# Two expert tables side by side: one gather of 8 KB rows in the place of two of 4 KB rows

**Profile.** The page is one execution under the profiler, slowest core; times in us unless marked ns, Lnnn a source line. Parts: engine busy times, 40 slices in busy tenths (PEclk is TensorE's granted clock), DMA queues, the critical chain, the costliest instruction groups (busy, mean ns, idle before and its releaser), DMA issues.

```text
span 978.4 us, 9275 instructions; the slowest of 8 cores (956.6 to 978.4 us)
## 1 busy us (share of the span) xinstructions
PE 813.1 (83%) x3322; PEld 527.6 (54%) x3322; DVE 443.2 (45%) x873; ACT 282.9 (29%) x623; POOL 304.9 (31%) x320
## 2 busy tenths in 40 slices
PE   0489777999999999998887985884879889888993
PEld 0157666888865887664455734562334334334441
DVE  0945665423134313374567222278683334334442
ACT  1260001064123102343772111212242334233332
POOL 1440010036702211040354010003646556546640
PEclk9789898996999997998997897895999999999997
DMA  9889996222335304034233283443999999999990
GB/s 281 285 251 292 336 297 221 87 86 87 113 147 167 140 1 172 23 118 172 86 123 136 92 226 133 179 166 118 317 328 310 329 327 323 329 308 306 326 361 27
DMA packets 41637, 198.75 MB, mean 203 GB/s; under 512 B 5254, under 2 KB 5510, under 8 KB 29688
## 3 DMA queue, kind: packets, MB, share of 16 engines
q0 software_dynamic: 29456, 115.29, 36.4%
q1 hardware_dynamic: 11232, 81.79, 23.9%
q10 hardware_dynamic: 904, 1.08, 0.3%
HBM read 197.06 MB, written 1.01 MB: 202 GB/s over the span
## 4 chain that ended last, share of the span: by engine, by line
PE 39%; DMA 30%; DVE 13%; ACT 6%; POOL 5%; issue 5%; SPq 0%; DVEq 0%; POOLq 0%; ACTq 0%
DMA mem<-u_in,mem 18%; PE ps L488 11%; DMA mem<-mods_in 7%; PE ps L476 7%; PE ps L917 4%; DVE mem L1287 3%; DMA mem<-sk_in 3%; PE ps L799 3%; PE ps L902 2%; DMA mem<-pos_in 2%; PE ps L716 2%; PE ps L744 1%; POOL mem L2011 1%; PE ps L763 1%; POOL mem L1980 1%
## 5 line engine op out<-in xcount | busy, mean ns | idle before, releaser
L476 PE MATMUL ps<-mem 128*128 128x256 f32 x768 | 175.8, 391 | 17.3 <-DMA mem<-slabs_in 6.7
L1737 DVE SCALAR_TENSOR_TENSOR mem<-mem,ps 128x1024 f32<-128x1024 f32 x86 | 105.1, 1222 | 152.5 <-DMA mem<-u_in,mem 146.6
L476 PEld LDWEIGHTS ps<-mem 128*128 128x128 f32 x768 | 149.5, 196 | 40.7 <-DMA mem<-slabs_in 7.6
L917 PE MATMUL ps<-mem 128*86 128x512 f32 x344 | 167.0, 609 | 1.1 <-ACT mem L1240 0.5
L488 PE MATMUL ps<-mem 128*86 128x256 f32 x656 | 156.6, 397 | 0.6 <-issue 0.6
L902 PE MATMUL ps<-h_parts,pair 86*128 86x512 f32 x344 | 112.7, 451 | 41.4 <-DVE mem L1737 39.8
L488 PEld LDWEIGHTS ps<-mem 128*86 128x86 f32 x656 | 104.7, 163 | 44.8 <-issue 9.5
L902 PEld LDWEIGHTS ps<-h_parts,pair 86*128 86x128 f32 x344 | 62.5, 195 | 112.3 <-DVE mem L1737 95.5
L2007 POOL DMA_INDIRECT mem<-u_in,mem x86 | 81.4, 946 | 132.6 <-DVE mem L1813 105.6
L2011 POOL DMA_INDIRECT mem<-v_in,mem x86 | 80.5, 937 | 86.8 <-PE ps L917 80.3
L917 PEld LDWEIGHTS ps<-mem 128*86 128x86 f32 x344 | 52.9, 157 | 65.0 <-issue 49.3
(11 more groups left out here) (345 smaller groups left out, 920.9 us busy)
## 6 DMA issues: line engine op xcount, KB each, us to landing
mem<-slabs_in SPq DMA_DIRECT2D x68, 1024.0 KB, 7.6
mem<-mods_in POOLq DMA_DIRECT2D x16, 1024.0 KB, 14.5
mem<-bf_in SPq DMA_DIRECT2D x4, 1024.0 KB, 17.1
mem<-x_in SPq DMA_DIRECT2D x1, 2048.0 KB, 13.9
mem<-pos_in SPq DMA_DIRECT2D x1, 2048.0 KB, 19.7
mem<-u_in,mem POOLq DMA_INDIRECT x86, 16.3
mem<-v_in,mem POOLq DMA_INDIRECT x86, 16.0
mem<-cst_in SPq DMA_DIRECT2D x1, 1323.0 KB, 19.2
```

The costliest lines, as they stand in the source:

```text
L476: mm = mm_(bank(key)[:, i * 256:(i + 1) * 256], hT[:, k, n * P:(n + 1) * P], slab(s + i)[:, k, :], start=(k == 0), stop=(k == KD - 1))
L917: mm = mm_(ps[0:OWN, a, :], actz[:, i % NZ, z:z + OWN], v_ring[:, i % GR, a * 512:(a + 1) * 512], start=(i == 0), stop=(i == OWN - 1))
L1737: STT(out=prod[:, i % 2, :], in0=u_ring[:, i % GR, :], scalar=1.0, in1=ps[:, b0:b0 + 2, :].rearrange("p a c -> p (a c)"), op0=ALU.mult, op ...
```

**Old kernel.**

| | before |
|---|---|
| median of 3 runs | 997.51 us (980.7 to 1021.18) |
| the profiled execution | 980.21 us |
| its slowest core (core 5) | span 978.4 us |
| spans of the eight cores | 956.6 to 978.4 us |
| busy on core 5 | PE 813.1, PEld 527.6, DVE 443.2, ACT 282.9, POOL 304.9 us |
| DMA on core 5 | 198.75 MB; HBM read 197.06 MB |

**Reference program.**

```
top_s, pos = lax.top_k(cand_s, PEER_TOPK)
idx = jnp.take_along_axis(cand_i, pos, axis=-1)
g = jax.nn.softmax(top_s, axis=-1)
act = jax.nn.gelu(jnp.einsum('nd,nhkd->nhk', xb, u[idx])) * g
return jnp.einsum('nhk,nhkd->nd', act, v[idx])
```

**Modification.** On the host the tables are joined, row by row, into one of 8 KB rows, before the timed program runs. In the kernel the two rings become one of six slots of 8 KB per partition, in the same memory, with u in the first half of a slot and v in the second. POOL issues one indirect DMA per column, after both waits. The dot and the v product wait for the same semaphore. The engines' other work and its order stay as they were.

```diff
-        u_ring = mem[:, 0:GR * D].rearrange("p (r c) -> p r c", r=GR)
-        v_ring = mem[:, GR * D:2 * GR * D].rearrange("p (r c) -> p r c", r=GR)
+        uv_ring = mem[:, 0:2 * GR * D].rearrange("p (r c) -> p r c", r=GR)
+        u_ring, v_ring = uv_ring[:, :, 0:D], uv_ring[:, :, D:2 * D]
...
-                pe.wait_ge(S(f"v_in{i % GR}"), 16 * (i // GR + 1))
+                pe.wait_ge(S(f"uv_in{i % GR}"), 16 * (i // GR + 1))
...
-                dve.wait_ge(S(f"u_in{i % GR}"), 16 * (i // GR + 1))
+                dve.wait_ge(S(f"uv_in{i % GR}"), 16 * (i // GR + 1))
...
                 if i >= GR:
                     pool.wait_ge(S("dot"), i - GR + 1)
-                pool.indirect_dma_start(u_ring[:, r, :], None, u_in, bass.IndirectOffsetOnAxis(ap=idxT[:, i:i + 1], axis=0))\
-                    .then_inc(S(f"u_in{r}"), 16)
-                if i >= GR:
                     pool.wait_ge(S("v_used"), i - GR + 1)
-                pool.indirect_dma_start(v_ring[:, r, :], None, v_in, bass.IndirectOffsetOnAxis(ap=idxT[:, i:i + 1], axis=0))\
-                    .then_inc(S(f"v_in{r}"), 16)
+                pool.indirect_dma_start(uv_ring[:, r, :], None, uv_in, bass.IndirectOffsetOnAxis(ap=idxT[:, i:i + 1], axis=0))\
+                    .then_inc(S(f"uv_in{r}"), 16)
...
+    uv = np.concatenate([I['peer_u'][0], I['peer_v'][0]], 1)
```

More of the change, by code:

```diff
@@ L200, in build_kernel @@
 def build_kernel(nc, x_in, pos_in, xt_in, post_in, brow_in, slabs_in, bf_in, vec_in, cst_in, lvl_in, wsm_in, rows_in,
-                 mrow_in, neg_in, m0_in, up_in, mods_in, c0_in, s0b_in, s0c_in, lruw_in, sk_in, u_in, v_in, y_out, c_out,
+                 mrow_in, neg_in, m0_in, up_in, mods_in, c0_in, s0b_in, s0c_in, lruw_in, sk_in, uv_in, y_out, c_out,
                  n_out, m_out, sb_out, sc_out, h_out):
@@ L2201 @@
             's0c': state(I['state_gla_S']).transpose(2, 0, 1, 3).reshape(64, 2, W), 'lruw': lruw,
-            'sk': I['peer_sub_keys'][0].reshape(16, P, P).transpose(2, 0, 1), 'u': I['peer_u'][0], 'v': I['peer_v'][0],
+            'sk': I['peer_sub_keys'][0].reshape(16, P, P).transpose(2, 0, 1), 'uv': uv,
         })
```

**Effect.** Run time went down by 1.5%.

Over ten runs of each kernel the time is 968.61 us in the median after (966.65 to 987.95) and 992.37 us before (979.75 to 1027.04). The ratio is 0.985, with a 95% interval of 0.9789 to 0.9911. The profiled execution took 965.98 us against 980.21, its slowest core (now core 6) spans 964.2 us against 978.4.

What follows compares the result with a forecast made beforehand. The prediction took the expert gather's DMA transfers as the bound: 980.2 - 8.2 (packets) + 1.3 (last gather) = 973.3 us, ratio 0.993, which made the median of 997.5 into 990 us. The range was 966 to 1008 us.

Steps and rivals of the forecast that it cites:

- Transfers bound the stage, PE is next: Expert gather stage: 3.29 us per column set by transfers, PE next at 2.66, so at most 54 us to win.
- Issue work on POOL: POOL's gather issues: 86 fall away, 103 us of POOL's time, but nobody waits for it, so no gain.
- Packets, -8.2 us: Gather's row packets, 22,016 of 4 KB to 11,008 of 8 KB: transfers 3% faster, -8.2 us.
- The worry about scattered rows: Expert gather: scattered 8 KB rows might not move as in-order slab rows, so 3% was taken instead of 4%.
- Bytes: Expert gather: nothing saved, 90.2 MB either way, 282 us at 320 GB/s.
- The ring, 0: Six-slot ring: u loses a step of lookahead, but a reserve of 8 us stays; 0, upper bound +39 us.
- First and last gather, +1.3: Stage ends: first dot some 1.6 us later at no cost; last dot waits for u and v, +1.3 us.
- Rival 1 (a limit of bytes): Gather transfers: the shared limit is one of bytes, so no packet gain; 981.5 us, chance 0.19.
- Rival 2 (the row is cut): Gather's 8 KB rows are cut in two, so packet count and rate stay; 981.5 us, chance 0.05.
- Rival 4 (the ring runs dry): POOL's wait for the v matmul: coarser ring runs dry, slower, 1005 us at 17 us landing; chance 0.12.
- Rival 3 (a cost per gather): Gather stage: cost is per gather, not per byte; faster by over 2%, -20 us to 960; chance 0.12.

Runs made afterwards that it cites:

- e6: Kernel after with each gather cut into two, of even and odd partitions (172 gathers, 8 KB packets); ratio to the kernel before 0.9876.
- b3: Kernel before with its two gathers of 4 KB rows reading the joined table (u and v rows adjacent), second run; ratio 0.9915.
- e9: Kernel before with the wait for the v product put ahead of the u gather too; ratio 0.9994.
- e2: Kernel before with its two gathers of 4 KB rows reading the joined table, first run; ratio 0.9891.
- e5: Kernel before with two 4 KB gathers out of one stacked table, u and v rows 64 MB apart; ratio 0.9992.
- b1: Kernel before, unchanged, run once more as reference; ratio 1, middle run 980.8 us.

**Why the prediction was right or wrong.**

The range (966 to 1008 us) held the 968.6, and the ratio of 0.985 lies within 2%, which had 0.78, though its interval reaches to 2.1%. The size was off: 0.993 was forecast, and that lies outside the measured interval. The 990 us lay 21 us too high. At a ratio of 0.985 it would have been 982.6, so 8 us of that are the ratio and 14 the base, a median of three scattered runs. That the range held, by 2.6 us, is partly luck: its lower end had been set on the scale of the profiled execution. By steps:

- *Transfers bound the stage, PE is next.* Right. The period went to 3.11 us, still over PE's 2.66, and DVE still waits for DMA.
- *Issue work on POOL.* Right: 938 ns per issue, 80.8 us of POOL's busy time gone, and nothing shows that anybody gained by it: e6 issues 172 gathers again and its time doesn't show it.
- *Packets, -8.2 us.* About right. From b3 to the kernel after, on one chip, the mean of the eight cores falls by 8.6 us and the slowest core by 9.0 (282.1 to 273.1), the middle run by 6.7. The worry about scattered rows didn't come true, as they ran at 336 to 338 GB/s, the slab stage's 338. The number of gathers changes in this step as well; e6 shows no part of it.
- *The place of the rows: no term in the sum.* This is the step that failed. *Bytes* says that nothing is saved, and goes on to the packets without asking whether the same bytes come at the same pace from other addresses. b3 has the bytes, the packets and the number of gathers of the kernel before, and only its rows lie side by side: the slowest core fell by 5.2 us (287.3 to 282.1), the middle run by 5.1 (980.8 to 975.7). So the slowest core of the first profiles gained 12.8 us from first issue to last dot, where -8.2 + 1.3 had been summed.
- *The ring, 0.* Right; e9 shows no price of the lost lookahead. The working was nearly right: landing 13.4 us against 15.2 forecast. Two things moved it: the period shrank (18.7 us for six), and the way from landing to the next issue is 4.98 us in the iteration shown below, where 4.55 was taken.
- *First and last gather, +1.3.* The first dot came 2.3 us later than before and cost nothing, as said (1.6 forecast). At the end no +1.3 shows by itself: last dot to end is 20.4 against 20.5, and a longer wait ahead of the last dot can't be told from the faster stage. It wasn't tried alone.
- *Rival 1 (a limit of bytes)* is out: the same eight cores, all busy, move 336 to 339 GB/s. *Rival 2 (the row is cut)* is out by the packet counts. *Rival 4 (the ring runs dry)* is out at six slots and true at four.
- *Rival 3 (a cost per gather)* isn't shown, and its 2% were not reached. Its sign, the share that trails off at the end, did go, but not with the number of gathers or the place of the rows. It is still there in b3, with 4 KB rows side by side (last dot at 951.2 us), and gone in e6, with 172 gathers of 8 KB rows (last dot at 950.5). Core 7 of b3, then of e6:

```profile
945.00:950.00 5.00, 4.97 (x16) 2.65 (x16) 2.46 (x4) 1.58 (x7) 0.00 (x0) 1.00 0.37 152
950.00:955.00 5.00, 4.11 (x10) 1.07 (x8) 1.23 (x2) 1.57 (x6) 0.00 (x0) 1.00 0.03 11
```

```profile
945.00:950.00 5.00, 5.00 (x15) 2.62 (x14) 1.37 (x4) 1.59 (x6) 0.00 (x0) 0.86 0.54 226
950.00:955.00 5.00, 5.00 (x14) 1.77 (x12) 1.23 (x2) 0.79 (x3) 0.00 (x0) 1.00 0.00 0
```

The iteration of the kernel after, core 6: dot, v product, and the issue that it frees.

```profile
820.32 1.22 DVE L1737 SCALAR_TENSOR_TENSOR mem<-mem,ps 128x1024 f32<-128x1024 f32 x1 [1.98 <-DMA mem<-uv_in,mem]
...
822.64 1.88 PE L917 MATMUL ps<-mem 128*86 128x512 f32 x4
...
825.30 0.94 POOL L2008 DMA_INDIRECT mem<-uv_in,mem  x1 [2.25 <-DVE mem L1737]
```

The v product ends at 824.52 and POOL issues at 825.30, 0.78 us later, where before 0.28 lay between 825.11 and 825.39. The wider row isn't the reason. e9 has 4 KB rows, but POOL passes both waits ahead of the u gather, and there it is 0.79 us as well (core 0; the v product ends at 822.65):

```profile
820.77 1.88 PE L917 MATMUL ps<-mem 128*86 128x512 f32 x4
...
823.44 0.94 POOL L2008 DMA_INDIRECT mem<-u_in,mem  x1 [0.49 <-issue]
```

So the extra half microsecond comes with two waits ahead of one issue; what takes it there, no run tells.

Two readings of the prediction are off and change nothing. The first full slice starts at 685 us and not at 674, with a rate of 317 GB/s; and the v products at 950.86 and 953.52 belong to the stretch behind that of 945 to 950 us, in which two others start 2.65 us apart:

```profile
945.57 1.88 PE L917 MATMUL ps<-mem 128*86 128x512 f32 x4
...
948.22 1.88 PE L917 MATMUL ps<-mem 128*86 128x512 f32 x4
```

The forecast also read the rows of two cores and took their mean gain, while the metric is the slowest core. The kernel before had cores 12 us apart over equal work; what brings them together counts in full for the slowest. The kernel after has them within 4.9 us in its first profile (268.1 to 273.0) and within 2.4 in its second (270.7 to 273.1).

**What to carry to other kernels.**

Where a stage is bound by gathers, look for a stage of the same kernel that has the new packet size with all cores busy: here the gathers reached that stage's rate whole. Then look at how far the cores are apart over equal work, since a change that evens them out moves the metric more than the mean. A change of layout also moves addresses, and that wants a term of its own, or a run that changes the addresses alone. Two tables that are always read with the same indices belong side by side: of the 1.5% here some 0.8% (0.3 to 1.4 by b3's interval) came with the neighbouring rows alone, still as two gathers of 4 KB rows. Before widening a ring's slot, count from landing to reuse: six slots of 1 MB had a queue to spare, four had not.

**What the runs showed of the hardware.**

- Gathers that fill partitions 0 to 63 or 64 to 127 alone, by turns, ran at 225 to 268 GB/s with the lanes busy all the time; the same bytes and packets over even or odd partitions ran at 332 to 337 GB/s. The Trainium skill ("SBUF — State Buffer", section "Can I just issue two DMAs to hit both halves?") says that two concurrent DMAs on the lower and the upper half reach only 6% more than one, and that all 16 ports are hit only by a transfer that spans all 128 partitions. The trace agrees in direction for the halves (225 to 268 GB/s against 337 to 339 for all 128 partitions). Beyond that it shows that 64 partitions spread over the whole span come near the full rate (332 to 337). No run here looked at a port itself.
- Rows of 4 KB that lie side by side, read by two gathers one after the other, run more evenly over the cores than rows 64 MB apart or in two tables: 326 to 330 GB/s (e2, b3) against 322 to 328 (e5) and 320 to 332 (b1). Why is open. The rate per core was measured, the place in memory of each row was not.
- The packet's size mattered with all eight cores busy: 4 KB at 328 to 330, 8 KB at 337 to 339 GB/s out of the same table (332 to 337 where they came in 172 gathers).
